# Between the layers: units split ahead of the second norm, four tiles scaled on GpSimd

## The edit

VectorE's order between the layers changes: the sum of tile 4 comes behind the first norm, units 2 to 5 are split ahead of the second root, and the remainder of the second W_in block comes behind unit 13. ScalarE's order changes with it: the square of tile 4 comes behind unit 1, units 4 and 5 come ahead of the second root, and the rounding of the second block comes behind unit 11. Tiles 4 to 7 are multiplied by RS on GpSimd, behind the last scatter. TensorE gets five extra products of constants into an unread bank ahead of the units, and the second block's products start once its high part is there, waiting for the low part only where it is first used.

```diff
@@ GpSimd, drain
                 scatter(layer, n - 1, last_scattered, YL)
+                pool.wait_ge(rs_ready, ROOTS_BACK)
+                for m in NORMS_BACK[1]:
+                    pool.wait_ge(x_summed, m + 1)
+                    nc.gpsimd.tensor_scalar(XN2[:, m, :], X[:, m, :], RS[:, m:m + 1], None,
+                                            ALU.mult).then_inc(xn2_ready, 1)
@@ ScalarE
                 root(NORMS_BACK[0])
-                square_back(4)
                 unit_out(0)
                 unit_out(1)
+                square_back(4)
+                unit_out(2)
                 square_back(5)
-                unit_out(2)
+                unit_out(3)
                 square_back(6)
-                unit_out(3)
+                unit_out(4)
                 square_back(7)
+                unit_out(5)
                 root(NORMS_BACK[1])
+                for u in range(6, 12):
+                    unit_out(u)
                 high(1, 1, 1, None)
-                for u in range(4, UNITS):
+                for u in range(12, UNITS):
                     unit_out(u)
@@ VectorE, between
                 low(0, 0)
-                for m in range(5):
+                for m in range(4):
                     summed(m)
                 normed(NORMS_BACK[0])
-                summed(5)
-                summed(6)
+                for m in range(4, 7):
+                    summed(m)
                 unit_split(0)
                 unit_split(1)
                 summed(7)
-                unit_split(2)
-                unit_split(3)
-                normed(NORMS_BACK[1])
+                for u in range(2, 6):
+                    unit_split(u)
+                rstd(NORMS_BACK[1])
+                for u in range(6, 14):
+                    unit_split(u)
                 low(1, 1)
-                for u in range(4, UNITS):
-                    unit_split(u)
+                unit_split(14)
+                unit_split(15)
@@ TensorE
                 for m in range(4, 7):
                     last_sums(m)
+                pe.wait_ge(x_summed, 4)
+                keep_running(5, 6)
...
-                def cin(n, par, idx, read):
-                    pe.wait_ge(win_low, n + 1)
+                def cin(n, par, idx, read, late=False):
+                    pe.wait_ge(win_high if late else win_low, n + 1)
...
+                        if late and ch == 0:
+                            pe.wait_ge(win_low, n + 1)
...
-                            cin(3 * j + idx, (j + idx) % 2, idx, 2 if j else None)
+                            cin(3 * j + idx, (j + idx) % 2, idx, 2 if j else None, late=j == 0 and idx == 1)
```

More of the change, by code:

```diff
@@ L368, in backbone @@
     NORMS_BACK = ((0, 1, 2, 3), (4, 5, 6, 7))
+    ROOTS_BACK = 9
     UNITS = 2 * NC
```

## The program it belongs to

```python
# layer 0, end of the experts
x = x + g2 * y
# layer 1, start of the mixer
hx = _rmsnorm(x, norm_mix[1]) * (1 + sc1) + sh1
b_gate, c_gate, xv = jnp.split(hx @ w_in, 3, axis=-1)
u = c_gate * xv
z = conv_w[0] * up[:, :-2] + conv_w[1] * up[:, 1:-1] + conv_w[2] * up[:, 2:]   # up: u padded
yx = (b_gate * z) @ w_out

def _rmsnorm(x, g):
    xf = x.astype(jnp.float32)
    y = xf * lax.rsqrt(jnp.mean(xf * xf, axis=-1, keepdims=True) + EPS)
    return (y * g.astype(jnp.float32)).astype(x.dtype)
```

## The kernel as it stood

| what | value |
|---|---|
| median of three runs | 1136.97 us |
| profiled execution, own time | 1140.17 us |
| its span | 1138.4 us, TensorE clock 0.981 of full |
| TensorE busy | 1072.9 us, 94% |
| VectorE / ScalarE busy | 803.5 us, 71% / 476.4 us, 42% |
| GpSimd busy | 171.1 us, 15% |
| ScalarE rounding of a W_in block (L1064), mean | 1060 ns |
| VectorE remainder of such a block (L1661), mean | 1223 ns |
| granted clock, 477 to 481 us / 481 to 490 / 490 to 500 / 500 to 515 | 0.59 / 1.00 / 0.66 / 1.00 |

### One profiled run, no edit

How to read it: one execution, slowest core, us unless ns; L and a number is a source line. 1 busy time by engine, 2 the same in 40 slices (tenths; PEclk the granted TensorE clock), 3 DMA queues, 4 the chain that set the end, 5 groups by cost and what they waited for, 6 DMA issues and landing times.

```text
span 1138.4 us, 14919 instructions
## 1 busy us (share of the span) xinstructions
PE 1072.9 (94%) x4735; PEld 792.2 (70%) x4735; DVE 803.5 (71%) x975; ACT 476.4 (42%) x673; POOL 171.1 (15%) x131
## 2 busy tenths in 40 slices
PE   4999999899999999679999999999999899999994
PEld 2554447577777777468888888878887577777772
DVE  5886997888888888756434434454574888888892
ACT  5211134366666764561111111142222366676661
POOL 2102021122223322200000000000000123223231
PEclk9989999999999999889999999999999999999998
DMA  9878649587988975713733223313133798998853
GB/s 369 324 272 302 271 172 408 228 276 210 290 295 273 358 227 130 249 38 111 277 126 115 85 81 129 129 38 147 74 130 137 278 350 264 326 347 290 262 128 47
DMA packets 81442, 243.65 MB, mean 214 GB/s; under 512 B 9441, under 2 KB 34233, under 8 KB 72125
## 3 DMA queue, kind: packets, MB, share of 16 engines
q1 hardware_dynamic: 62436, 188.88, 44.0%
q0 software_dynamic: 17344, 48.30, 16.4%
q10 hardware_dynamic: 1560, 5.26, 1.3%
HBM read 216.19 MB, written 40.89 MB: 226 GB/s over the span
## 4 chain that ended last, share of the span: by engine, by line
PE 77%; DVE 11%; DMA 5%; issue 3%; ACT 2%; POOL 0%; POOLq 0%; DVEq 0%; ACTq 0%
PE PS L2140 21%; PE PS L2009 8%; PE PS L2154 7%; PE PS L2295 7%; PE PS L2296 7%; PE PS L2299 7%; PE PS L2160 6%; PE PS L2121 3%; DVE ACC L1227 3%; PE PS L1861 3%; DMA XG<-h_dram,TOKI 2%; PE PS L1823 2%; DMA WAE<-in_w_ada_dram 2%; PE PS L2024 1%; ACT SQ L777 1%
## 5 line engine op out<-in xcount | busy, mean ns | idle before, releaser
L1483 DVE TENSOR_TENSOR WL<-RAW,WH 128x1024 fp32r<-128x1024 f32 x184 | 216.6, 1220 | 2.9 <-ACT WH L972 2.9
L972 ACT ACTIVATE WH<-RAW 128x1024 fp32r x176 | 176.4, 1053 | 32.6 <-issue 21.4
L2140 PE MATMUL PS<-WH,XTH 128*128 128x512 f32 x368 | 147.3, 400 | 2.1 <-ACT XTH L963 1.2
L2140 PE MATMUL PS<-WH,XTL 128*128 128x512 f32 x368 | 144.0, 391 | 0.0
L2295 PE MATMUL PS<-HTH,WINH 128*128 128x512 f32 x368 | 143.3, 389 | 0.3 <-DVE WINL L1661 0.3
L2140 PE MATMUL PS<-WL,XTH 128*128 128x512 f32 x368 | 143.5, 390 | 0.0
L2296 PE MATMUL PS<-HTL,WINH 128*128 128x512 f32 x368 | 143.2, 389 | 0.0
L2299 PE MATMUL PS<-HTH,WINL 128*128 128x512 f32 x368 | 113.2, 389 | 0.0
L2154 PE MATMUL PS<-WDR,HETF 128*128 x184 | 87.0, 595 | 3.9 <-ACT HETF L976 2.3
L1576 DVE SCALAR_TENSOR_TENSOR YO<-PS,WOF,ROWS 128x1024 f32<-128x1024 f32 x45 | 57.8, 1284 | 34.1 <-PE PS L2160 27.7
L2140 PEld LDWEIGHTS PS<-WH,XTH 128*128 128x128 f32 x368 | 69.3, 188 | 17.5 <-ACT XTH L963 2.8
(11 more groups left out here) (264 smaller groups left out, 1815.4 us busy)
## 6 DMA issues: line engine op xcount, KB each, us to landing
RAW<-in_moe_w_gate_dram SPq DMA_DIRECT2D x32, 1024.0 KB, 7.4
RAW<-in_moe_w_up_dram SPq DMA_DIRECT2D x32, 1024.0 KB, 10.6
WDR<-in_moe_w_down_dram SPq DMA_DIRECT2D x32, 1024.0 KB, 10.4
WA<-in_w_ada_dram SPq DMA_DIRECT2D x28, 1024.0 KB, 7.9
WAE<-in_w_ada_dram SPq DMA_DIRECT2D x12, 1024.0 KB, 9.2
WINR<-in_conv_w_in_dram SPq DMA_DIRECT2D x24, 512.0 KB, 3.8
SLAB<-in_w_ada_dram SPq DMA_DIRECT2D x8, 1024.0 KB, 12.2
X<-x_dram SPq DMA_DIRECT2D x16, 512.0 KB, 5.8
```

Of the source, the lines that this page charges most:

```text
L972: nc.scalar.activation(piece_of(WH[par], i), raw_piece(at, i), ACT.Copy).then_inc(w_high, 1)
L1483: V.tensor_tensor(piece_of(WL[par], i), raw_piece(e, i), piece_of(WH[par], i).bitcast(f32), ALU.subtract).then_inc(w_low, 1)
L2140: ins = T.matmul(bank(2), x[:, ch, :], w[par][:, :, ch, :], start=ch == 0 and i == 0, stop=ch == NC - 1 and i == 2)
```

## Timing with the edit

Change in run time: +1.1%.

The changed kernel takes 1152.14 us (median of six, 1150.36 to 1153.95); the kernel before took 1137.64 us beside it (1136.47 to 1140.85). The ratio is 1.0106, with a 95% interval of 1.0087 to 1.0124. The profiled execution took 1152.59 us, with a span of 1150.8 us.

A forecast was written before the change was run, and what follows sets the result against it. It took TensorE's wait for all eight scaled tiles before unit 8's transposes as the bound. Resuming 3.4 us later, less 1.4 for one unit, plus 1.3 for late weight work, gave about +3.3 us: 1140.3 us, range 1136.5 to 1145.0.

The forecast's parts named there:

- The bound: Between the layers, TensorE's transposes of unit 8, queued behind unit 4's products, wait for all eight scaled tiles; idle 5.37 us before.
- The sum: Between the layers: 3.4 us later resumption of TensorE, minus 1.4, plus 1.3, about +3.3 us.
- The later root: Second norm's root on VectorE: starts near 489.9 us, not 485.85, behind more work; scaling then starts near 491.4.
- 1.0 to 1.1 us per tile on GpSimd: Scaling of tiles 4 to 7, priced from GpSimd's memset row: 4.2 us for four, against 2.74 on VectorE.
- The strongest slower case: Scaling of tiles 4 to 7: GpSimd needs 2 us per tile, for 1144.5 us.
- The faster case: At TensorE's restart: earlier splits and extra products keep the clock full, worth up to 2.5 us; the rest overlaps, 1135.5 us.
- The work behind the restart: TensorE after resuming: one unit less saves about 1.4 us; weight rounding and remainder between late units cost 1 to 1.5.
- One unit less: TensorE after resuming: unit 4's products are already done, saving about 1.4 us at the lower clock.
- the late rounding of the second weight block: Rounding on ScalarE (1.06 us) and remainder on VectorE (1.22) fall between late units, adding about 1 to 1.5 us.
- The five extra products: On TensorE ahead of the units: they fit in an idle gap; the sum saved before the first norm is spent waiting.

## Review

### Why the prediction missed

The main cause of the measured outcome is GpSimd's rate at the multiply. It took 11.55 us for the norm's four tiles of 128x1024 where VectorE took 2.74, and TensorE, whose next transposes needed them, stood idle 14.07 us in place of 5.37. With the scaling put back on VectorE, and everything else of the change kept, the kernel took 1140.98 us beside 1138.92 for the kernel before; with it on GpSimd, the changed kernel took 1152.14 beside 1137.64. With the scaling alone moved to GpSimd and the order of work as before, the kernel took 1146.3 us beside 1138.92. The stretch below runs from GpSimd's clearing of the accumulator ACC, ahead of the first sums, to the first product of the second W_in block; it took 45.4 us before and 57.0 in the changed kernel.

- **The bound was named rightly for the changed kernel, not for the one before.** The prediction held that TensorE's order puts the transposes of unit 8 behind unit 4's products, that all eight scaled tiles must be there first, and that this wait bounds the stretch in both kernels. In the changed kernel's trace exactly those transposes wait, 14.07 us, and GpSimd's scaling releases them. In the kernel before the tiles were complete near 490.1 us, and TensorE waited on to 492.35 for the split of unit 4, which stood in VectorE's order behind the scaling and a weight block's remainder. The sum counted from TensorE's restart and allowed for unit 4, so this reading did not spoil it.
- **The later root was sized about rightly.** The root of the second norm was put near 489.9 us and scaling near 491.4; they began at 489.79 and 491.30. Counted from GpSimd's clearing of ACC, the root moved from 24.2 to 29.3 us, by 5.0, where the sum had 4.0; the changed execution reached the stretch 1.1 us sooner, and the absolute times hid that, so the agreement to 0.1 us is luck.
- **The step that failed: 1.0 to 1.1 us per tile on GpSimd.** That term, 4.2 us for four, measured 11.55, and its excess of 7.4 us is most of the miss (3.3 us of loss forecast, 14.5 measured between the medians). It was taken from a memset row, 3.52 us for 4,096 columns, which only writes. With a copy in place of the multiply a tile took 1.04 to 1.50 us, and the kernel, executed once, 1143.48 us, inside the predicted range; a multiply by a constant took 2.76 and by a row's factor 2.83. The memset's rate was near that of a copy alone, and no guide to the multiply.
- **The strongest slower case was too mild.** It allowed 2 us per tile and 1144.5 us (four tiles at 2 us are 3.8 us more than the 4.2 of the sum, which gives 1144.1). The real rate was beyond it, so the range ended too low and the chance of slower by over 0.5% was 0.24 for what came out at 1.06%.
- **The faster case did not come.** It had the clock at its full level through the restart, 1135.5 us. With the scaling on GpSimd TensorE's granted clock was 0.50 from 494 to 503 us, its lower level of 1.2 GHz, and even with the scaling on VectorE it was 0.50 from 494.5 to 497.4, right behind the restart.
- **The work behind the restart was sized rightly, in both its terms.** One unit less (1.4 us off) and the late rounding of the second weight block (1.3 us on) should nearly cancel. From TensorE's restart to the second block's first product it took 14.7 us before and 14.6 after. Unit 4's products were 1.45 us of the 14.7; from unit 8's transposes on it took 13.2 us before (493.80 to 507.03) and 14.6 after. The late remainder shows as an idle time of 1.23 us ahead of unit 14's products, 0.17 before unit 15's in the kernel before.
- **The five extra products were said to fit an idle gap, at no cost.** Not quite: in the changed kernel they ran until 477.8 us, while the first tiles were ready at 474.4, and ScalarE began the first unit's output 17.8 us behind the clearing of ACC, 16.6 before. These 1.2 us are likely why the root moved 5.0 and not 4.0. With the scaling on VectorE, the first unit began 3.4 us later with the five products than without. It made no difference in the time that could be seen: 1141.05 us without them and 1140.98 with them.

Contention between GpSimd and VectorE shows and is small beside the multiply. Beside GpSimd's multiply a pair of VectorE's subtractions of 128x512 took 2.09 us, 1.29 otherwise, and GpSimd's first tile took 3.08 us, the others 2.83. Where VectorE had more to do under it, with the scaling alone moved, the slowest tile took 4.14 us and all four 12.76. Beside the copies the same pair of subtractions took 2.85 us, and a copy 1.29 to 1.50 against 1.04 alone. The Trainium skill, GPSIMD Engine Reference, section Key points, says that the two share SBUF interfaces and that VectorE's instructions with two SBUF inputs or in a 2-port mode contend; the subtractions, which have two SBUF inputs, agree. But three of four tiles took 2.83 us with VectorE idle, so contention explains at most 0.2 us of 11.55.

The Trainium skill, GPSIMD Engine Reference, section Engine selection, advises VectorE for elementwise work, puts GpSimd at about half its speed for two inputs, and calls one input roughly line-rate. The advice holds. The rate does for the copy (1.04 us at best for 1,024 columns, 0.88 for the memset), but not for the multiply: 2.83 us against VectorE's 0.69 (2.74 for four), a factor of four. The measurement decides.

What stays open: the medians differ by 14.5 us, the two traces by 12.4. About 1.9 us of the 12.4 lie behind the stretch (1150.8 less 517.5 against 1138.4 less 507.0), and the changed trace came to the stretch 1.1 us sooner. Executions of one kernel differ by more than that: thirty of the kernel before ranged from 1133.84 to 1143.61 us. Behind the stretch the traces of the eight kernels measured range from 628.8 to 633.3 us without regard to what was changed, so nothing is laid to the change there. Nor is it settled whether the new order by itself, with the scaling on VectorE, costs its 3.0 us of stretch: its ratio of 1.0013 (0.9994 to 1.0032) allows nothing as well. The two variants of it, without the five products (1.0023, 1.0004 to 1.0043) and with units 4 and 5 behind the root (1.003, 1.0014 to 1.0046), were slower by a little, so a cost of about 2 us is likelier than none.

### What to carry to other kernels

Price work that moves to another engine from that engine's own row for the same operation. A row that only writes came near a copy here (0.88 us a tile against 1.04 alone), and the multiply cost nearly three times as much as the copy. If the page has no such row, the range must hold a factor of three, above all where an in-order TensorE waits for the last tile. Before work is pulled ahead of a wait, ask what the wait needs: every square, unit and split in front of the root delays the tiles that TensorE waits for. The gain, unit 4's 1.45 us of products ahead of the wait, can be had once; with units 4 and 5 behind the root again the stretch from the first unit on was the same within 0.2 us.

### What the runs showed of the hardware that was not expected

- GpSimd, f32, 128x1024, SBUF to SBUF: copy 1.04 us alone and 1.29 to 1.50 beside VectorE's splits, multiply by a constant 2.76, by a factor per row 2.83 us, both beside an idle VectorE; VectorE 2.74 us for four of the latter.
- VectorE's subtractions went on beside a GpSimd multiply: the pair ran from 491.69 to 493.78 us, inside GpSimd's first tile (491.30 to 494.37), in 2.09 us in place of 1.29.
- GpSimd's queue shows two reconfigurations of 0.67 us (the changed kernel, at 473.9 us) ahead of its multiplies; the view of the copy's line shows none. They lay in idle time.
- In the changed kernel TensorE's granted clock was 1.00 from 481 to 490 us, where it was busy 5.60 of 9.00 us, and 0.64 in the next 10 us, in which it did nothing: 1.00 at their start and 0.50 (1.2 GHz) from 494 us on. Behind the restart products took 0.78 us at first and 0.48 later, and how long that lasted differed between executions: they were back at 0.48 us 2.9 us behind the restart in one, and still at 0.78 us 5.0 us behind it in another.
